# Moving one product, some first loads and a head rotation in a fused transformer-block kernel on eight cores

### What is the reference?

```python
sh1, sc1, g1, sh2, sc2, g2 = split(silu(c) @ w_ada + b_ada, 6)      # and the same from c_ctx
h  = rmsnorm(x, norm1_g) * (1 + sc1) + sh1                          # 512 x 2048
hc = rmsnorm(ctx, norm1_g) * (1 + csc1) + csh1                      # 256 x 2048
parts, cparts = split(h @ w_in, 8), split(hc @ w_in, 8)             # q, f_fwd, f_bwd, i, g; q, k, v
# HGRN2: f = lb + (1 - lb) * sigmoid(z); bidirectional gated recurrence over 8 heads
# differential attention: k and q rotated (rope), softmax(q1 k1) - lam * softmax(q2 k2), 8 heads
x = x + g1 * (concat(hgrn2, attention) @ w_out)
x = x + g2 * peer(rmsnorm(x, norm2_g) * (1 + sc2) + sh2)            # gathers rows of two expert tables
y = rmsnorm(x, final_norm_g)
```

### What was edited?

Four things. The opening's quarter 2 of unit 0 goes from its place behind modulation unit 29 to behind the last one and its turned row, and quarter 2 of unit 1 from behind unit 30 to behind unit 29; the opening's quarters wait for each feature tile of `h_lo` instead of all four. The next stage's first two `light` buffers, its four `ada2` buffers, its bias and its floors get fixed places on top of the opening's stage buffers, and their first loads are issued by the opening, once 30 modulation units are done. The pattern of the wide gates has one more product in step 6 and one less in step 9 of each twelve. In `keys_and_weights` heads 0 to 3 are rotated one step later, and GpSimd's sum `own` is made behind the third head.

```diff
-def quarter_of_unit(nc, pe, k, n, q):
+def quarter_of_unit(nc, pe, k, n, q, ready=None):
...
     for kt in kts:
         w = slice(kt % 8 * P, (kt % 8 + 1) * P)
+        if ready is not None:
+            pe.wait_ge(ready, 2 * kt + 2)
...
+WIDE_GATES = Wide(0, 5, (2, 2, 2, 2, 2, 2, 2, 1, 1, 0, 0, 0))
...
+def load_light(sp, k, dram, l):
+
+    if l >= LIGHT_STAGES:
+        sp.wait_ge(k.light_used, l - LIGHT_STAGES + 1)
+    sp.dma_start(k.light[l % LIGHT_STAGES][:], dram["w_light"][l // 8, :, l % 8 * LIGHT:(l % 8 + 1) * LIGHT]).then_inc(k.light_in[l % LIGHT_STAGES], 16)
...
-STEPS_AT = {8 * q + 13 + u: (q, u) for q in range(3) for u in range(2)}
+STEPS_AT = {13: (0, 0), 14: (0, 1), 21: (1, 0), 22: (1, 1), 29: (2, 1)}
...
-        stage = [sb(f"ada_stage{s}", [P, UNIT]) for s in range(STAGES)]
+        places = [sb(f"ada_stage{s}", [P, UNIT]) for s in range(STAGES)]
+        stage = [places[(s - 2) % STAGES] for s in range(STAGES)]
...
             for m in range(5, 7):
                 load_half(sp, k, dram, m)
 
+            sp.wait_ge(z["mod_used"], 30)
+            for d, name in ((MIN, "floor_min"), (MAJ, "floor_maj")):
+                sp.dma_start(k.floor[d][:], dram[name].to_broadcast([P, NEAR])).then_inc(k.floor_in, 16)
+            for l in range(LIGHT_STAGES):
+                load_light(sp, k, dram, l)
+            for i in range(len(k.st)):
+                WIDE_GATES.load(sp, dram, None, k.st, k.st_in, k.bias, k.bias_in, i)
...
             def step(q, u):
-                pe.wait_ge(z["h_lo"], 8 * q + 8)
-                quarter_of_unit(nc, pe, k, u, q)
+                quarter_of_unit(nc, pe, k, u, q, ready=z["h_lo"])
...
             turn_row(MOD1_CHUNKS - 1)
+            step(2, 0)
             step(3, 0)
             step(3, 1)
...
-WIDE_GATES = Wide(0, 5, (2, 2, 2, 2, 2, 2, 1, 1, 1, 1, 0, 0))
...
             def load_wide(b):
                 for i in wide.at(b):
-                    wide.load(sp, dram, z, st, s_a, bias, z["bias_in"], i)
+                    if i >= len(st):
+                        wide.load(sp, dram, z, st, s_a, bias, k.bias_in, i)
...
-            for d, name in ((MIN, "floor_min"), (MAJ, "floor_maj")):
-                sp.dma_start(floor[d][:], dram[name].to_broadcast([P, NEAR])).then_inc(z["floor_in"], 16)
-            for l in range(LIGHT_STAGES):
-                load_light(l)
...
-ROTATED_AT = {2: 0, 4: 1, 6: 2, 9: 3, 13: 4, 17: 5, 21: 6, 24: 7}
+ROTATED_AT = {3: 0, 5: 1, 7: 2, 10: 3, 13: 4, 17: 5, 21: 6, 24: 7}
...
-            g.tensor_tensor(own[:], k.h_hi[:, :, 0:OWN].bitcast(F32), k.h_lo[:, :, 0:OWN].bitcast(F32), ALU.add).then_inc(z["own"], 1)
...
                 g.tensor_tensor(rot[:], rot[:], rtmp[:], ALU.add).then_inc(z["kr"], 1)
+                if h == 2:
+                    g.tensor_tensor(own[:], k.h_hi[:, :, 0:OWN].bitcast(F32), k.h_lo[:, :, 0:OWN].bitcast(F32), ALU.add).then_inc(z["own"], 1)
...
+            k.stage_place = nc.sbuf_base
+            at = lambda n, shape, offset: nc.alloc_sbuf_tensor_at(n, shape, F32, offset=k.stage_place + 4 * offset)
+            k.st = [at(f"ada2_{s}", [P, WIDE], s * WIDE) for s in range(4)]
+            k.light = [at(f"light{s}", [P, LIGHT], 2 * UNIT + s * LIGHT) for s in range(LIGHT_STAGES)]
+            k.bias = at("mod2_bias", [1, WIDE], 3 * UNIT)
+            k.floor = [at(f"floor{d}", [P, NEAR], 3 * UNIT + WIDE + d * NEAR) for d in range(2)]
```

More of the change, by code:

```diff
@@ L211, in store @@
         nc.scalar.activation(mrow[:], bank[0:1, :], ACT.Copy).then_inc(read, 1)
+WIDE_GATES = Wide(0, 5, (2, 2, 2, 2, 2, 2, 2, 1, 1, 0, 0, 0))
 MOD1_CHUNKS = ADA1 // 4
 STAGES = 6
-STEPS_AT = {8 * q + 13 + u: (q, u) for q in range(3) for u in range(2)}
+LIGHT_STAGES = 2
+def load_light(sp, k, dram, l):
[3 more added lines that the diff above has]
+STEPS_AT = {13: (0, 0), 14: (0, 1), 21: (1, 0), 22: (1, 1), 29: (2, 1)}
 def opening(nc, k, dram):
@@ L226, in opening @@
         kz = k.z
-        stage = [sb(f"ada_stage{s}", [P, UNIT]) for s in range(STAGES)]
+        assert nc.sbuf_base == k.stage_place
+        places = [sb(f"ada_stage{s}", [P, UNIT]) for s in range(STAGES)]
+        stage = [places[(s - 2) % STAGES] for s in range(STAGES)]
         square = [sb(f"squares{s}", [P, TOK]) for s in range(2)]
@@ L428, in _ @@
             turn_row(MOD1_CHUNKS - 1)
+            step(2, 0)
             step(3, 0)
             step(3, 1)
+EARLY_WIDTH = 3 * UNIT + WIDE + 2 * NEAR
 GATE_STEPS = 4 * (GATE_UNITS - OPENING_UNITS)
 QUERY_GROUPS = 4
-LIGHT_STAGES = 2
 LIGHTS_AT = [2] * 4 + [1, 0] * (8 * (QUERY_GROUPS - 1))
@@ L457, in gates_and_weights @@
         kz, wide = k.z, WIDE_GATES
+        assert nc.sbuf_base == k.stage_place
+        early = sb("loaded_early", [P, EARLY_WIDTH])
+        st, bias, light, floor = k.st, k.bias, k.light, k.floor
         whole, turned = sb("whole_tokens", [P, TOK]), sb("turned_tokens", [P, TOK])
-        own, light = sb("h_own", [P, KT, OWN]), [sb(f"light{s}", [P, LIGHT]) for s in range(LIGHT_STAGES)]
+        own = sb("h_own", [P, KT, OWN])
         row, sig, raw_part = sb("own_rows", [P, 512]), sb("part_sigmoid", [P, 4 * OWN]), sb("part_raw", [P, 4 * OWN])
         dup = sb("twice_identity1", [P, OWN])
-        st, acc, bias, mrow = [sb(f"ada2_{s}", [P, WIDE]) for s in range(4)], sb("mod2_acc", [P, WIDE]), sb("mod2_bias", [1, WIDE]), sb("mod2_row", [1, 512])
+        acc, mrow = sb("mod2_acc", [P, WIDE]), sb("mod2_row", [1, 512])
         query = sb("hg_query", [P, HEADS, OWN])
-        f_min, floor = sb("f_min", [P, MINT]), [sb(f"floor{d}", [P, NEAR]) for d in range(2)]
+        f_min = sb("f_min", [P, MINT])
         f = (f_min, k.keep)
@@ L473, in gates_and_weights @@
         V = S[:, 0:(LEVELS + 1) * OWN]
-        names = ("const_in floor_in whole turn turned turned_out own row l_used fold t_read silu sig f1 f2 lf zero near cum eb kx qx qi key kd x ex diag ab far far_read lv pr col "
-                 "acc mod_sum mod_row mod_stored bias_in share_out")
+        names = ("const_in whole turn turned turned_out own row fold t_read silu sig f1 f2 lf zero near cum eb kx qx qi key kd x ex diag ab far far_read lv pr col "
+                 "acc mod_sum mod_row mod_stored share_out")
         z = {n: sem("p2_" + n) for n in names.split()}
-        s_l, s_a = ([sem(f"p2_{n}{s}") for s in range(w)] for n, w in (("light_in", LIGHT_STAGES), ("ada2_in", len(st))))
+        s_l, s_a = k.light_in, k.st_in
         block = ctx.enter_context(nc.Block())
@@ L512, in _ @@
                     if l + LIGHT_STAGES < 8 * QUERY_GROUPS:
-                        load_light(l + LIGHT_STAGES)
+                        load_light(sp, k, dram, l + LIGHT_STAGES)
                 load_wide(b + 2)
@@ L640, in own_rows @@
             def own_rows(g):
-                act.wait_ge(z["l_used"], 8 * g + 8)
+                act.wait_ge(k.light_used, 8 * g + 8)
                 if g:
@@ L759, in active_part @@
                 v.tensor_tensor(query[:, 4 * g:4 * g + 4].rearrange("p h n -> p (h n)"), raw_part[:], sig[:], ALU.mult).then_inc(z["silu"], 1)
-            dve.wait_ge(z["floor_in"], 32)
+            dve.wait_ge(k.floor_in, 32)
             for b in range(GATE_STEPS):
@@ L781, in _ @@
                 for i in wide.at(b):
-                    wide.product(nc, dve, k, z, st, s_a, acc, bias, z["bias_in"], i)
+                    wide.product(nc, dve, k, z, st, s_a, acc, bias, k.bias_in, i)
             collect(HEADS - 1)
@@ L797, in light_unit @@
                     last = mm(M[side, :], own[:, kt], light[l % LIGHT_STAGES][:, t * 512:(t + 1) * 512], start=kt < 2, stop=kt >= KT - 2)
-                last.then_inc(z["l_used"], 1)
+                last.then_inc(k.light_used, 1)
             def fold(g):
@@ L1780, in program @@
             k.keep = sb("kept_head", [P, TOK], F32, c1)
+            k.light_in, k.st_in = [k.semaphore(nc, f"light_in{s}", passing=True) for s in range(LIGHT_STAGES)], [k.semaphore(nc, f"ada2_in{s}", passing=True) for s in range(4)]
+            k.light_used, k.bias_in, k.floor_in = (k.semaphore(nc, n, passing=True) for n in ("light_used", "ada2_bias_in", "floor_in"))
             k.lb, k.omlb = (sb(n, [P, 2, HEADS], F32, c1) for n in ("lower_bound", "one_minus_lb"))
+            k.da_query = sb("da_query", [P, HEADS, OWN], F32, c1)
+            k.stage_place = nc.sbuf_base
[4 more added lines that the diff above has]
+            k.floor = [at(f"floor{d}", [P, NEAR], 3 * UNIT + WIDE + d * NEAR) for d in range(2)]
             opening(nc, k, dram)
-            k.da_query = sb("da_query", [P, HEADS, OWN], F32, c1)
             gates_and_weights(nc, k, dram)
```

### What does the profiler show before the change?

The page is one execution under the profiler, slowest core; times in us unless marked ns, Lnnn a source line. Parts: engine busy times, 40 slices in busy tenths (PEclk is TensorE's granted clock), DMA queues, the critical chain, the costliest instruction groups (busy, mean ns, idle before and its releaser), DMA issues. The chain is left out here.

```text
span 1464.2 us, 14233 instructions; the slowest of 8 cores (1448.3 to 1464.2 us)
## 1 busy us (share of the span) xinstructions
PE 906.1 (62%) x4506; PEld 615.1 (42%) x4506; DVE 773.9 (53%) x1013; ACT 299.5 (20%) x482; POOL 438.8 (30%) x414
## 2 busy tenths in 40 slices
PE   1588679998998986889859899987810000000005
PEld 0144457766676765676517688732300000000001
DVE  4342336757665844665303210012488998777786
ACT  4211424434444321221113221111100000000001
POOL 0000145246413531211100000000247877655660
PEclk9577888887999899999888999987755555555555
DMA  8997497877786716674465556789999999999994
GB/s 278 329 343 245 129 281 211 275 222 201 226 260 216 236 49 190 235 226 156 153 216 163 166 171 231 241 267 348 335 336 342 332 342 338 342 341 336 343 332 164
DMA packets 82297, 371.44 MB, mean 254 GB/s; under 512 B 10264, under 2 KB 17240, under 8 KB 56688
## 3 DMA queue, kind: packets, MB, share of 16 engines
q1 hardware_dynamic: 60304, 228.41, 49.3%
q0 software_dynamic: 18432, 134.23, 26.8%
q10 hardware_dynamic: 3488, 7.90, 1.4%
HBM read 360.51 MB, written 9.99 MB: 253 GB/s over the span
## 5 line engine op out<-in xcount | busy, mean ns | idle before, releaser
L1465 POOL DMA_INDIRECT ring<-in_u,expert x64 | 119.3, 1865 | 368.5 <-DVE expert L1675 325.0
L1585 PE MATMUL p_rows<-x_own,twice_identity 64*64 64x512 f32 x8 | 7.8, 1081 | 355.3 <-DVE h L1717 355.3
L142 PE MATMUL p_unit<-h_hi,unit_high 128*128 128x512 f32 x384 | 174.6, 455 | 11.2 <-DVE h_lo L369 6.1
L1682 DVE SCALAR_TENSOR_TENSOR mod_scale<-ring,h 128x2048 f32<-128x2048 f32 x64 | 146.8, 2293 | 31.9 <-DMA ring<-in_u,expert 26.9
L143 PE MATMUL p_unit<-h_lo,unit_high 128*128 128x512 f32 x384 | 161.9, 422 | 0.0
L144 PE MATMUL p_unit<-h_hi,unit_low 128*128 128x512 f32 x384 | 161.1, 419 | 0.0
L1585 PEld LDWEIGHTS p_rows<-x_own,twice_identity 64*64 64x64 f32 x8 | 1.1, 202 | 360.8 <-issue 360.8
L1465 POOL DMA_INDIRECT ring<-in_v,expert x64 | 131.1, 2048 | 65.7 <-DVE mod_gate L1717 26.4
L199 DVE SCALAR_TENSOR_TENSOR mod_acc<-ada,c_act,mod_acc 128x1024 f32<-128x1024 f32 x75 | 109.7, 1463 | 24.5 <-DMA ada<-in_w_ada 21.1
L121 DVE TENSOR_TENSOR unit_low<-unit_raw,unit_high 128x1024 fp32r<-128x1024 f32 x48 | 64.2, 1339 | 97.5 <-ACT unit_high L113 97.5
L142 PEld LDWEIGHTS p_unit<-h_hi,unit_high 128*128 128x128 f32 x384 | 80.5, 210 | 69.7 <-issue 55.1
(11 more groups left out here) (306 smaller groups left out, 1755.7 us busy)
## 6 DMA issues: line engine op xcount, KB each, us to landing
ada<-in_w_ada SPq DMA_DIRECT2D x80, 512.0 KB, 8.4
ada_stage<-in_w_ada SPq DMA_DIRECT2D x32, 1024.0 KB, 16.2
unit_raw<-in_w_head SPq DMA_DIRECT2D x48, 512.0 KB, 8.8
light<-in_w_light SPq DMA_DIRECT2D x32, 512.0 KB, 8.1
value_weights<-in_w_iv SPq DMA_DIRECT2D x32, 512.0 KB, 5.4
ring<-in_w_out SPq DMA_DIRECT2D x16, 1024.0 KB, 8.3
ring<-in_w_query SPq DMA_DIRECT2D x16, 1024.0 KB, 32.7
ada_0b<-in_w_ada SPq DMA_DIRECT2D x16, 512.0 KB, 4.9
```

The lines of the kernel that those rows point to most:

```text
L142: mm(dst, hi[:, w], tok(k.h_hi, kt), start=kt == 0, stop=False)
L1465: nc.gpsimd.indirect_dma_start(ring[row_place(n)][:], None, dram[table], bass.IndirectOffsetOnAxis(expert[:, pick:pick + 1], 0)).then_inc( ...
L1682: v.scalar_tensor_tensor(products[:], ring[row_place(pick)][:], 1.0, h2[:], ALU.mult, ALU.mult, accum_out=pre[:, pick:pick + 1]).then_inc( ...
```

### How fast was the old version?

| what | value |
|---|---|
| device time, median of 3 runs | 1469.7 us (1463.37 to 1487.07) |
| profiled execution, device time | 1466.15 us |
| profiled execution, span of the slowest core (core 5) | 1464.2 us |
| spans of the 8 cores | 1448.3 to 1464.2 us |
| busy: PE, PEld, DVE, ACT, POOL | 62%, 42%, 53%, 20%, 30% |
| DMA | 371.44 MB, mean 254 GB/s |
| 100 to 140 us: PE busy, granted clock, DMA share | 33.85 of 40 us, 0.70, 0.92 |
| 140 to 150 us | 6.61 of 10 us, 0.93, 0.00 |
| 150 to 160 us | 6.36 of 10 us, 0.56, 0.01 |
| 160 to 170 us | 7.64 of 10 us, 1.00, 0.26 |
| 180 to 190 us | 3.32 of 10 us, 0.66, 0.84 |
| 220 to 300 us | 80.00 of 80 us, 0.81, 0.68 to 0.97 |
| 550 to 600 us | 35.87 of 50 us, 0.90, 0.70 |

### Faster or slower?

Run time went down by 1.1%.

| what | before | after |
|---|---|---|
| device time, median of 6 runs | 1468.24 us | 1447.45 us (1442.31 to 1459.38) |
| ratio after to before, 95% interval | | 0.9885 (0.9851 to 0.9918) |
| profiled execution: device time, span of the slowest core | 1466.15, 1464.2 us (core 5) | 1457.61, 1455.7 us (core 0) |
| spans of the 8 cores | 1448.3 to 1464.2 us | 1424.4 to 1455.7 us |

A forecast was written before the change was run, and what follows sets the result against it. Stages stand between barriers, so time saved in one moves all that follows. Opening 9, early loads 9 and key stage 5 sum to 23 us, less 3 for the clock: 1449 us, 8 times in 10 between 1438 and 1463.

The forecast's parts named there:

- The opening: End of the opening: last modulation unit about 4.5 us earlier, moved product filling TensorE's 6.1 us wait, higher clock; 9 us gained.
- starting tile by tile: End of the opening: final products start as each h_lo tile is ready, not after all four; 1 to 3 us earlier.
- The early loads: Gate stage: 3 MB loaded while the DMA stood idle remove 9 of TensorE's 14.8 us of waits for light weights.
- The later rotation: Key stage: with GpSimd's shorter start, hides most of TensorE's 7.4 us wait for the first rotated key; 5 us gained.
- GpSimd's shorter start: Key stage: helps the later rotation hide the first rotated key's wait; counted within the same 5 us.
- a late key of the fourth head: Key stage, slow side: head 3's key waits behind GpSimd's moved sum; with the clock cost, 1473 us; no separate chance given.
- A lower clock giving back 3 us: Whole kernel: TensorE, busy without a gap at clock 0.81 from 220 us on, may lose part of the gain; 3 us off.
- denser work holding the clock at 0.81: Denser first 200 us keep TensorE at 0.81 where it had 1.00 (400-450, 600-650 us); costs 23 us; no separate chance given.

### Why was the prediction right in its time and wrong in one of its steps?

The forecast was 1449 us, and 1447.45 us was measured. Its terms were 9 us for the opening, 9 for the early loads and 5 for the later rotation, less 3 for a lower clock. Measured by stage (mean of the cores), the opening gave 8.7 us, the gate stage 13.6, and the key stage took 5.5 more. The main cause of the gain is that work fills idle time at the end of the opening. The DMA queue, idle from 140 to 165 us, carries the next stage's first 3 MB: put back behind the barrier, they made the gate stage 9.8 us longer. TensorE's waits there carry a product: with the old order the opening was 7.6 us longer. The stages together gave 17.4 us.

- **The opening: right.** The forecast had the last modulation unit 4.5 us earlier, the moved product inside TensorE's 6.1 us wait for the last quarter of h, and a higher clock in the products behind it. Against the start of the quarter before (quarter 2) the last unit ended 4.9 us earlier, the wait was 0, and the granted clock in 150 to 160 us was 1.00 (2.4 GHz) in place of 0.56; in the stretch before, TensorE was busy 9.08 of 10 us instead of 6.61. With the old order and the old wait put back the opening took 7.6 us more. The forecast's 1 to 3 us for starting tile by tile were not measured apart.
- **The early loads: right, slightly small.** The forecast took 9 of the 14.8 us of waits for light weights. Over the cores that wait fell by 7.8 us, and with the loads alone moved back the gate stage took 9.8 us more (12 against the mean of four profiles of the changed stage). The stage's own spread of 6 us is wider than the miss.
- **The pattern of the wide products: left out.** It was in the diff and had no term. It took away 13.1 us of TensorE's wait for the sum of VectorE's wide products, but with the old pattern put back the stage was only 2.8 us longer (5 against the mean of the four profiles): most of that wait was passed on to VectorE's and ScalarE's next results. Its own gain is small and not settled.
- **The later rotation: wrong, and this is the step that failed.** The forecast said that a later rotation hides most of the 7.4 us wait for the first rotated key, 5 us gained. That wait grew to 10.4 us, a new one of 3.2 us came at the fourth head and one of 2 us at the first softmax weights, against 2.4 us less at the fifth head. Put into the old kernel alone, the later steps made the key stage 4.4 us longer; with the old steps in the new kernel it was back at 205.2 us. Of the 5.5 us lost, 3.5 are longer waits of TensorE and 2.0 are its work at a lower granted clock (0.893 for 0.906), which falls to 1.2 GHz a second time at the end of the wait for the first softmax weights. The wait for the key was read as if TensorE asked too early; in the traces VectorE is late. In the old kernel already the permuted key lay ready for 8.4 us (577.1 to 585.5) before VectorE took it, and a request made later does not shorten that. In the first six steps of each group of eight it has two or three wide products a step (1.28 us each, many of them behind a load), and moving the rotation one step later puts three more of them ahead of its sine product: now the permuted key lay ready for 13.1 us, from 554.9 to 567.98. The Trainium skill (TensorE: Matmul & The Clock Gate, "Architectural detail: the array is 16× 32×32, not 1× 128×128") states that VectorE's queue is a strict first-in, first-out one and only TensorE may reorder, its weight loads; the trace agrees, since the sine product stood behind products that waited 2.43 us for a load while its own input was there. Taking the sine product ahead of three products cut the first wait to 3.0 us and gained nothing, as the maximum stood behind the same queue and the wait for the first softmax weights grew from 2.0 to 7.2 us. That the queue is what costs is therefore read from the traces and not shown by a run: whether moving both would gain was not tried.
- **GpSimd's moved sum: no effect that shows.** The forecast counted GpSimd's shorter start among the 5 us, and feared a late key of the fourth head behind the moved sum. With the sum moved and the rotation at its old steps the key stage took 205.2 us (204.8 before) and the fourth head had no wait; with the later rotation alone it had one of 3.2 us. So that wait is the rotation's.
- **A lower clock giving back 3 us: not seen where it was expected.** The mean granted clock of the gate stage was 0.905 before and 0.924 after. The gain is not from that: the old gate stage, in the run with the later rotation alone, took 390.1 us at 0.924 too. The key stage did get a lower clock, 0.893 for 0.906, but with its longer waits, and not through denser work. The rival, denser work holding the clock at 0.81, did not come about: two cores stood at that level in the gate stage after, four before.

The gate stage's 4.6 us over its term and the 3 us set aside for the clock offset most of the 10 us by which the rotation missed; that the total came out right is in this part luck. That the rotation costs is shown in the key stage, in six profiles with the late steps (207.0 to 210.3 us; granted clock 0.893 to 0.908) against two with the old ones (204.8 and 205.2; 0.906 and 0.915). In the whole time it is within the noise: ratio 1.0009 (0.9984 to 1.0034) when it was put in alone.

### What carries over to other kernels?

The idle DMA time in front of a barrier is the cheapest time for the next stage's first loads, if their buffers can lie on ones already given up: 3 MB there were worth about 10 us here. A wait that names a result should be followed one step further, to what stood in the queue of the engine that makes it; issuing the request later only helps if that queue is shorter then. And a wait taken away is worth what the whole stage loses, not its own length: here 13.1 us of waits for one result were worth 3 to 5.

### What did the runs show of the hardware?

The granted clock differs between the cores of one execution, by pairs, and the slowest core of each of these two profiles (0 after, 5 before) is one with a low clock in the gate stage. From 200 to 300 us of after, cores 0, 1, 2 and 3 in this order:

```profile
200.00:300.00 100.00, 97.27 (x459) 74.80 (x459) 66.87 (x115) 44.23 (x66) 44.84 (x67) 0.79 0.72 229
...
200.00:300.00 100.00, 96.73 (x465) 74.83 (x464) 68.49 (x116) 43.31 (x65) 41.83 (x67) 0.79 0.76 235
...
200.00:300.00 100.00, 93.66 (x476) 69.32 (x475) 67.80 (x114) 43.73 (x66) 43.10 (x66) 0.93 0.74 240
...
200.00:300.00 100.00, 88.28 (x452) 67.70 (x452) 66.69 (x114) 44.22 (x66) 44.31 (x67) 0.93 0.74 235
```

All four ran the same code, and TensorE was busy 88 to 97 of the 100 us, but cores 0 and 1 had 0.79 and cores 2 and 3 had 0.93. The gate stage took 385 and 383 us on the first two against 371 and 376 us on the others. Before, cores 2 to 5 were the low ones (0.87 to 0.89 of the stage, against 0.92 to 0.94). Core 5 before stood at 0.81 from 220 to 300 us, between the two levels of 1.2 and 2.4 GHz.

The Trainium skill (TensorE: Matmul & The Clock Gate, "Part 1: The HAM clock gate") states a third level of 13/16 (81.2%), to which a current limiter takes a whole die while three or more of its cores run dense matmuls. The level agrees with 0.81; here, though, cores 0 and 1 had it and cores 2 and 3, which the profile counts to the same die, did not, and the measurement decides.
